# Branch A's gates and projection woven into the linear attention in 32 pieces, its results kept in DRAM

**Profiler page.** The page is one execution under the profiler, slowest core; times in us unless marked ns, Lnnn a source line. Parts: engine busy times, 40 slices in busy tenths (PEclk is TensorE's granted clock), DMA queues, the critical chain, the costliest instruction groups (busy, mean ns, idle before and its releaser), DMA issues. The chain is left out here.

```text
span 1532.3 us, 16068 instructions
## 1 busy us (share of the span) xinstructions
PE 1266.8 (83%) x5968; PEld 936.5 (61%) x5968; DVE 719.9 (47%) x1079; ACT 462.4 (30%) x653; POOL 141.1 (9%) x148
## 2 busy tenths in 40 slices
PE   5999888788895575679999997999369999999950
PEld 4888666576673545546666665787256666666630
DVE  4411144545445847721111211523657676767735
ACT  4421244535333132211111111432035444444400
POOL 0000000000000000000000000000023334344410
PEclk9999999899997656789999999899569999999985
DMA  5210200010000000021111101511627888899708
GB/s 192 72 39 1 61 28 17 28 44 1 28 1 0 1 0 1 1 82 42 41 41 41 61 21 46 219 69 55 278 90 305 326 328 337 332 352 352 296 31 329
DMA packets 38070, 175.85 MB, mean 115 GB/s; under 512 B 8689, under 2 KB 8962, under 8 KB 23426
## 3 DMA queue, kind: packets, MB, share of 16 engines
q1 hardware_dynamic: 26498, 149.95, 25.9%
q0 software_dynamic: 9216, 16.80, 3.0%
q10 hardware_dynamic: 2304, 8.39, 1.4%
HBM read 166.72 MB, written 25.17 MB: 125 GB/s over the span
## 5 line engine op out<-in xcount | busy, mean ns | idle before, releaser
L1865 DVE TENSOR_TENSOR wguL<-wgu,wguH 128x2048 fp32r<-128x2048 f32 x64 | 145.8, 2281 | 3.1 <-ACT wguH L1825 3.0
L1825 ACT CAST wguH<-wgu 128x2048 fp32r<-128x2048 f32 x64 | 118.7, 1904 | 26.8 <-PEq L1442 26.8
L1654 PE MATMUL ps<-wdn,avT 128*128 128x512 f32 x256 | 117.0, 600 | 1.9 <-DVE avT L1876 1.9
L1766 PE MATMUL ps<-wguH,hgH 128*128 128x512 f32 x256 | 113.7, 444 | 4.7 <-DVE hgL L1871 4.7
L1082 PE MATMUL ps<-hH,wH 128*128 128x512 f32 x256 | 106.1, 414 | 0.0
L1146 DVE TENSOR_TENSOR m<-gs,ps 128x512 f32<-128x512 f32 x16 | 11.0, 687 | 202.3 <-ACT gs L1115 202.3
L1766 PE MATMUL ps<-wguL,hgH 128*128 128x512 f32 x256 | 101.1, 395 | 0.0
L1766 PE MATMUL ps<-wguH,hgL 128*128 128x512 f32 x256 | 101.0, 394 | 0.0
L1082 PE MATMUL ps<-hL,wH 128*128 128x512 f32 x256 | 99.7, 389 | 0.0
L1082 PE MATMUL ps<-hH,wL 128*128 128x512 f32 x256 | 99.7, 389 | 0.0
L1115 ACT ACTIVATE gs<-ps 128x1024 f32<-128x1024 f32 x16 | 16.4, 1024 | 220.3 <-PE ps L1082 220.3
(11 more groups left out here) (305 smaller groups left out, 2481.9 us busy)
## 6 DMA issues: line engine op xcount, KB each, us to landing
wgu<-in_w_gate SPq DMA_DIRECT2D x32, 1024.0 KB, 8.7
wgu<-in_w_up SPq DMA_DIRECT2D x32, 1024.0 KB, 12.5
wdn<-in_w_down SPq DMA_DIRECT2D x32, 1024.0 KB, 7.1
wd<-in_wd SPq DMA_DIRECT2D x8, 1536.0 KB, 6.4
xin<-in_x SPq DMA_DIRECT2D x16, 512.0 KB, 3.4
w_raw<-in_wqk SPq DMA_DIRECT2D x6, 1024.0 KB, 4.9
wv_raw<-in_wv SPq DMA_DIRECT2D x2, 2048.0 KB, 9.0
h_rows<-h ACTq DMA_DIRECT2D x8, 512.0 KB, 2.6
```

What stands on the lines that cost most here:

```text
L1654: mm = pe.matmul(ps[:, 5 + n, :], avT[u][:, c, :], wdn[w][:, c, n * HALF:(n + 1) * HALF], start=(c == 0), stop=(c == 1))
L1766: mm = pe.matmul(ps[:, 2 + u, :], x[u][:, k, :], m[:, :, k, :], start=(k == 0 and n == 0), stop=(k == KD - 1 and n == 2))
L1825: nc.scalar.copy(wguH[w % 2][:, :, ks, :], wgu[w][:, :, ks, :]).then_inc(wguH_ready, 1)
L1865: nc.vector.tensor_tensor(wguL[w][:, :, ks, :], wgu[w][:, :, ks, :], wguH[w % 2][:, :, ks, :].bitcast(F32), ALU.subtract).then_inc(wguL_re ...
```

**Starting point.**

| what | value |
|---|---|
| median of 3 runs | 1540.48 us (1537.7 to 1544.27) |
| the profiled execution's own time | 1534.28 us |
| its span | 1532.3 us |
| PE busy | 1266.8 us (83%) |
| DVE busy | 719.9 us (47%) |
| ACT busy | 462.4 us (30%) |
| mean granted TensorE clock | 0.901 |
| the two pairs of the linear attention | about 470 to 654 us |
| gates and branch projections | about 661 to 945 us |
| experts | about 1150 to 1485 us |

**Reference program.**

```python
h = rms_norm(x, norm_mix_gain)
a_q, a_k, a_v, b_q, b_k, b_v, b_r, b_lr, gate_cols = split(h @ w_in)
y_a = chunk_band_attention(a_q, a_k, a_v, ...)                       # 8 heads
log_a = log_sigmoid(b_lr @ b_gate_up + b_gate_bias) / 16
o_b = gla_chunked(b_q, b_k, b_v, log_a)                              # 4 heads
y_b = rms_norm(o_b, b_out_gain) * silu(b_r)
g_a, g_b = split(sigmoid(gate_cols), 2)
merged = g_a * (y_a @ proj_a) + g_b * (y_b @ proj_b)
x = x + merged @ w_out
h = rms_norm(x, norm_ffn_gain)
x = x + hier_moe(h, ...)     # per expert e: (silu(h @ w_gate[e]) * (h @ w_up[e])) @ w_down[e]
```

**Patch.** The column blocks of branch A (gates and projection, 8 blocks of two halves, each half a gate product and a branch product) make 32 chunks. They are issued on PE between the steps of the linear attention: 19 slots per pair, of which three (SKIP) hold none. ACT and DVE get the matching splits, sigmoids and products. To make room, the levels use one set of four banks, the state product and the transposes one bank each; the chunks use banks 6 and 7. The values of branch B and its output gates are written to DRAM in the projection stage and read back tile by tile; branch A's gated results go to DRAM too and are added after. The later stage then holds branch B alone and loads half of `wout`, the first rows of x and the router's weights beside it. In the experts the loops of all engines are written out, and POOL gathers into three buffers with indices read in place.

```diff
+SKIP = (3, 11, 18)
...
+        def load_block(sp, n):
+            b, k = n // KD, n % KD
+            if n >= 2:
+                sp.wait_ge(branch_psum, 2 * n - 2)
+            sp.dma_start(gw[n % 2][:, 0:KD * P], wd[k][:, b * KD * P:(b + 1) * KD * P]).then_inc(gw_in[n % 2], 16)
...
+            sp.dma_start(gw[n % 2][:, KD * P:], wd[k][:, base:base + A_W]).then_inc(gw_in[n % 2], 16)
+        def gate_products(pe, j, bank, free):
+            n, half = j // 2, j % 2
+            if half == 0:
+                pe.wait_ge(gwL_ready, n + 1)
+            if free > 0:
+                pe.wait_ge(gs_ready, free)
+            for k in range(KD):
+                piece = slice(k * P, (k + 1) * P)
+                for m, (w, h) in enumerate(((gwH, hH), (gwH, hL), (gwL, hH))):
+                    mm = pe.matmul(ps[:, bank, :], w[n % 2][:, piece], h[:, k, half * HALF:(half + 1) * HALF],
+                                   start=(k == 0 and m == 0), stop=(k == KD - 1 and m == 2))
+            mm.then_inc(gate_psum, 1)
+        def branch_products(pe, j, src, bank, free):
+            n, half = j // 2, j % 2
+            if half == 0:
+                pe.wait_ge(gw_in[n % 2], n // 2 * 32 + 32)
+            if free > 0:
+                pe.wait_ge(m_done, free)
+            for k in range(A_W // P):
+                mm = pe.matmul(ps[:, bank, :], gw[n % 2][:, (KD + k) * P:(KD + k + 1) * P],
+                               src[:, k, half * HALF:(half + 1) * HALF], start=(k == 0), stop=(k == A_W // P - 1))
+            mm.then_inc(branch_psum, 1)
+        def high_gates(act, n):
+            act.wait_ge(gw_in[n % 2], n // 2 * 32 + 32)
+            if n >= 2:
+                act.wait_ge(branch_psum, 2 * n - 2)
+            nc.scalar.copy(gwH[n % 2][:], gw[n % 2][:, 0:KD * P]).then_inc(gwH_ready, 1)
+        def low_gates(dve, n):
+            dve.wait_ge(gwH_ready, n + 1)
+            nc.vector.tensor_tensor(gwL[n % 2][:], gw[n % 2][:, 0:KD * P], gwH[n % 2][:].bitcast(F32),
+                                    ALU.subtract).then_inc(gwL_ready, 1)
+        def sigmoid(act, j, bank):
+            act.wait_ge(gate_psum, j + 1)
+            if j >= 2:
+                act.wait_ge(m_done, j - 1)
+            nc.scalar.activation(gs[j % 2][:], ps[:, bank, :], ACT.Sigmoid).then_inc(gs_ready, 1)
...
+                    for g, kept in ((1, vb), (2, rs)):
+                        for t in range(T):
+                            sp.wait_ge(v_taken, g * T + t + 1)
+                            sp.dma_start(y_t[t][:, (g - 1) * HALF:g * HALF], kept[:, t, :]).then_inc(spilled, 16)
...
+            vbt = [at(f"vbt{u}", [P, 2 * P], F32, 96 + u) for u in range(2)]
+            rst = [at(f"rst{u}", [P, 2 * P], F32, 98 + u) for u in range(2)]
+            vr_in = [sem(f"vr_in{u}") for u in range(2)]
+            SLOTS = 3 + LEVELS + T
+            chunk_at, c = {}, 0
+            for slot in range(B_PAIRS * SLOTS):
+                if slot % SLOTS not in SKIP and c < 4 * KD:
+                    chunk_at[slot] = c
+                    c += 1
+            assert c == 4 * KD
...
+            def fill_pe(pe, slot):
+                if slot in chunk_at:
+                    c = chunk_at[slot]
+                    j = c // 2
+                    if c % 2 == 0:
+                        gate_products(pe, j, 6, j)
+                    else:
+                        branch_products(pe, j, yaT, 7, j)
+            def fill_act(act, slot):
+                if slot in chunk_at:
+                    c = chunk_at[slot]
+                    if c % 2 == 0:
+                        sigmoid(act, c // 2, 6)
+                    elif c % 4 == 1:
+                        high_gates(act, c // 4 + 1)
+            def fill_dve(dve, slot):
+                if slot in chunk_at:
+                    c = chunk_at[slot]
+                    j = c // 2
+                    if c % 4 == 2:
+                        low_gates(dve, c // 4 + 1)
+                    if c % 2 == 1:
+                        dve.wait_ge(gs_ready, j + 1)
+                        dve.wait_ge(branch_psum, j + 1)
+                        if j >= 2:
+                            dve.wait_ge(m_moved[j % 2], j // 2 * 16)
+                        nc.vector.tensor_tensor(mo[j % 2][:], gs[j % 2][:], ps[:, 7, :], ALU.mult).then_inc(m_done, 1)
+            def fill_sp(sp, slot):
+                if chunk_at.get(slot, 0) % 4 == 3:
+                    load_block(sp, chunk_at[slot] // 4 + 2)
+                c = chunk_at.get(slot - 3, 0)
+                if c % 2 == 1:
+                    j = c // 2
+                    sp.wait_ge(m_done, j + 1)
+                    sp.dma_start(y_t[T + j // 2][:, (j % 2) * HALF:(j % 2 + 1) * HALF],
+                                 mo[j % 2][:]).then_inc(m_moved[j % 2], 16)
             with nc.Block() as block:
+                @block.sync
+                def _(sp):
+                    def load_tile(n):
+                        p, t = n // T, n % T
+                        if n >= 2:
+                            sp.wait_ge(u_psum, n - 1)
+                            sp.wait_ge(yb_ready, n + 1)
+                        cols = slice(p * 2 * P, (p + 1) * 2 * P)
+                        sp.dma_start(vbt[n % 2][:], y_t[t][:, cols]).then_inc(vr_in[n % 2], 16)
+                        sp.dma_start(rst[n % 2][:], y_t[t][:, HALF + p * 2 * P:HALF + (p + 1) * 2 * P]).then_inc(vr_in[n % 2], 16)
+                    for n in range(2):
+                        load_tile(n)
+                    for slot in range(B_PAIRS * SLOTS + 3):
+                        fill_sp(sp, slot)
+                        p, t = slot // SLOTS, slot % SLOTS - 3 - LEVELS
+                        if t >= 0 and p * T + t + 2 < B_PAIRS * T:
+                            load_tile(p * T + t + 2)
...
+                        fill_pe(pe, p * SLOTS)
                         pe.wait_ge(decay_ready, p + 1)
...
                         mm.then_inc(cum_psum, 1)
+                        fill_pe(pe, p * SLOTS + 1)
                         pe.wait_ge(kd_ready, p + 1)
...
+                        fill_pe(pe, p * SLOTS + 2)
                         for l in range(LEVELS):
                             pe.wait_ge(lev_ready, p * LEVELS + l + 1)
...
-                            if l >= 2:
-                                pe.wait_ge(att_part, p * LEVELS + l - 1)
+                            if l >= 1:
+                                pe.wait_ge(att_part, p * LEVELS + l)
...
-                                mm = pe.matmul(ps[:, (l % 2) * 4 + n // 4, (n % 4) * P:(n % 4 + 1) * P],
+                                mm = pe.matmul(ps[:, n // 4, (n % 4) * P:(n % 4 + 1) * P],
...
                             mm.then_inc(lev_psum, 1)
+                            fill_pe(pe, p * SLOTS + 3 + l)
...
+                                pe.wait_ge(vr_in[t % 2], (p * T + t) // 2 * 32 + 32)
...
-                                    mm = pe.matmul(o[h], att[:, h * T + t, :], vb[:, t, bass.ds(p * 2 * P + h * P, P)],
+                                    mm = pe.matmul(o[h], att[:, h * T + t, :], vbt[t % 2][:, h * P:(h + 1) * P],
...
-                                pe.matmul(ps[:, 4 + t % 2, 0:2 * P], kdT[:, t, :], vb[:, t, bass.ds(p * 2 * P, 2 * P)],
+                                pe.matmul(ps[:, 4, 0:2 * P], kdT[:, t, :], vbt[t % 2][:],
                                           start=True, stop=True).then_inc(u_psum, 1)
...
+                            if t < T:
+                                fill_pe(pe, p * SLOTS + 3 + LEVELS + t)
...
+                        fill_act(act, p * SLOTS)
+                        fill_act(act, p * SLOTS + 1)
                         act.wait_ge(kd_psum, p + 1)
                         nc.scalar.copy(kdT[:], two(4).rearrange("p (t c) -> p t c", c=P)).then_inc(kdT_ready, 1)
                         for l in range(1, LEVELS):
                             act.wait_ge(diff_ready, p * NL + l)
                             nc.scalar.activation(ef[l % 2][:], df[l % 2][:], ACT.Exp).then_inc(exp_ready, 1)
+                            if l >= 2:
+                                fill_act(act, p * SLOTS + l)
                         for t in range(T):
+                            fill_act(act, p * SLOTS + 8 + t)
...
+                            fill_dve(dve, p * SLOTS + 1 + l)
                             take(l - 1)
                             dve.wait_ge(att_part, p * LEVELS + l)
                         take(LEVELS - 1)
                         for t in range(T + 1):
+                            fill_dve(dve, p * SLOTS + 9 + t)
...
+            @block.tensor
+            def _(pe):
+                for j in range(2 * KD, 4 * KD):
+                    u = j % 2
+                    gate_products(pe, j, 2 * u, j - 1)
+                    branch_products(pe, j, ybT, 2 * u + 1, j - 1)
+            @block.scalar
+            def _(act):
+                for n in range(KD, 2 * KD):
+                    sigmoid(act, 2 * n, 0)
```

(161 more changed lines are left out.)

180 lines of the change are left out of this document (32 added, 148 removed).

**Forecast.** PE was taken to bound the gates stage but not the linear attention, where it waits for DVE. The sum -142 + 60 - 7 - 6 - 12 = -107 us took 1540.5 to about 1434; predicted 1437 us, range 1412 to 1475.

**Outcome.** The edit saved 5.8% of the run time.

The changed kernel took 1452.99 us (median of 4 runs, 1449.86 to 1455.19) against 1542.38 us before (median of 4 runs, the three of the table ahead and one more): a ratio of 0.9416, with a 95% interval of 0.9387 to 0.9445. The profiled execution took 1454.12 us, its span is 1452.3 us.

The account below looks back on a forecast made before the run.

Parts of the forecast that it names:

- Halving the gates stage: Gates and branch projections: half of the full stage, 16 gate and 16 branch products, moves out, 142 us less.
- The idle stretch ahead of it and the earlier loads of the output weights: Between pairs and gates, PE's 7 us standstill goes; half the output weights already being there gives 6 us more.
- What the pairs grow by: Linear attention: 122 us per pair against 92, so 60 us more for both.
- uncovered waits: Linear attention pairs: 15 us per pair for waits no chunk covers, from the head and the single set of banks.
- the filled PE would hold the full clock: Linear attention pairs: PE filled with chunks runs at full clock as in the gates, 107 us of work per pair.
- the way by DRAM: Writes and reads by way of DRAM fall where the DMA share is 0.00 to 0.10 and cost nothing.
- The experts: Experts stage: most of PE's 16.1 us of waits for gathered rows goes, counted as 12 us less.
- The strongest way to a slower kernel: Pairs: chunks and steps wait in order at PE's lower clock, ending near 1658 us; chance of slower 0.03.

**Why the prediction was right in direction and main cause, and 16 us too low.**

The prediction was 1437 us with a range of 1412 to 1475; measured were 1452.99 us. Its sum said 107 us less (1434 us; the 3 us between are not explained in it); the medians show 89 us and the traces 80 us.

**The main cause is the weaving.** With the 32 chunks (the gate and branch products) of branch A taken out of the gaps of the linear attention and set together behind it, everything else kept, the kernel took 1547.88 us, 94.9 us more than woven and a ratio of 1.0065 to the kernel before. In the traces the pairs and the chunks one after the other take 207.5 + 142.5 = 350.0 us, woven 256.1 us. Two things give the gain, and both show in the windows. PE was idle for 71.7 us of the pairs before (183.6 us less 111.9 us busy) and is idle for 29.3 us of them now (256.1 less 226.8): 42 us. And PE's busy time in them grew by 114.9 us only, for chunks that take 142.5 us by themselves, as the granted clock rose from 0.62 and 0.68 to 0.97 and 0.95: 28 us. Together these are 70 us (183.6 + 142.5 less 256.1). The other 24 of the 94 us are the price of the room for the chunks, which the kernel with the chunks apart pays in its pairs and gets nothing for. A level's matmuls, 3.79 us at half clock, now take 2.06 us. DVE set the pace of the levels before: one came every 5.56 us, whether its matmuls had taken 2.49 or 3.78 us. So the faster clock alone would have brought little there; it pays because the time it frees is filled.

**Halving the gates stage: right.** Moving the chunks out was to take 142 us off it, and it fell from 287.0 to 143.8 us. The idle stretch ahead of it and the earlier loads of the output weights, 13 us expected, gave 6.7 + 5.2 + 3.1 = 15.0 us.

**What the pairs grow by: mis-sized.** The forecast of 122 us per pair, 60 us more for both, was made of 107 us of PE work at full clock and 15 us of uncovered waits. Measured were 126.9 and 129.2 us, 72.5 us more. The waits were sized right: PE was idle for 15.1 and 14.1 us. The work was not: PE was busy for 111.8 and 115.1 us, 12.8 us more for both. The step that failed is that the filled PE would hold the full clock, as in the gates stage (0.99); it held 0.97 and 0.95. Five of the 16 gate products took 7.3 to 7.4 us, where one at full clock takes 5.7 us, and the first matmuls of the second pair took 3.70 us where those of the first took 2.02 us: some 10 us together.

Part of the idle time, 9.5 us, lay in ACT's order, which the forecast did not look at. In the token tiles each gate product waited for the sigmoid of the one before, queued on ACT behind a tile's normalisation and a table load of 1.28 us, and the product behind the last of these waits, 2.12 us, ran partly at half clock in both pairs (7.4 us). With ACT's part issued one step earlier, the pairs took 246.1 us and the kernel 1443.4 us. That is 123 us a pair, near the forecast, but made of less idle time (21.6 us for both in place of 30) and of more work (224.5 us in place of 214). The Trainium skill, page "ScalarE: Activation LUTs", section "What ACT_TABLE_LOAD costs", gives 1283 ns for the load and 1380 ns for a drain besides. The trace agrees on the load; a drain is not seen in it, as the square root ahead ended at 568.02 us, the load ran from 568.04 to 569.32 us and the sigmoid began at 569.33 us. So a switch costs 1.3 us here.

**The price of the room: partly overlooked.** Making room in PSUM and SBUF for the chunks, with nothing woven in, costs 24 us in the pairs (207.5 us against 183.6 us). Giving the levels their two sets of banks back took 12.8 us off that. The prediction said that the way by DRAM costs nothing; without the weaving, 9.2 us of waits for these rows show in the pairs, and 2.8 us once the levels have two sets of banks again. In the woven kernel no such wait is among its rows; that the chunks cover it, and that the price therefore did not add to the forecast in full, is an inference. With most of the chunks' matmuls left out, the pairs still took 223.3 us: 39.7 of the 72.5 us of growth stay with about a sixth of the chunks' PE work.

**The experts: wrong.** Of 16.1 us of waits for gathered rows 12 us were to go; the stage fell by 2.1 us, 12.2 us of waits stayed, and with that part of the change undone the stage took 352.9 us against 351.9 us. The step that failed took the third buffer for an earlier gather. POOL issues in order, and the changed loop has the gather of three experts ahead behind the scatter that waits for the current output, so it leaves POOL 10.1 us ahead of its rows' use (median), where it was 8.8 us before: little more than the copies of the indices is saved. With the two swapped it leaves 19.0 us ahead, the stage took 342.2 us and the waits were gone. The times of that kernel, 1442.96 to 1449.11 us, are too scattered to show it.

**Left out of the sum:** 5.6 us ahead of the first pair. The low-rank product ahead of the pairs starts 3.2 us later: 1.2 us were lost earlier, and it stands behind an idle time of 3.52 us in place of 1.59 us for a DVE result that now follows a split of the chunks' first weights, and its first 5 us ran at half clock.

**The strongest way to a slower kernel did not come about.** It had chunks and steps waiting for one another with PE at the lower clock throughout. The chunks waited for one another at six places only (9.5 us), and the filled PE held 0.95 of the clock or more.

**What to carry to other kernels.**

Look for PE's idle time in a stage that another engine paces, and for independent matmul work in a stage that PE paces; price the move by the idle time that is filled, plus the busy time that a higher clock gives back, less the banks and buffers that it takes from the paced stage. When work is woven in, follow every small part of it on the other engines as well: each sits in an in-order queue, and a sigmoid or a gather placed behind a wait that it does not need gives back part of the gain, 10 us here in each case. A third gather buffer, with the loops written out, brought about 1 us here until the instruction that fills it was also issued earlier.

**What was not expected of the hardware.**

PE's granted clock followed short gaps that came again and again: in the levels of the first pair with one set of banks and no chunks, PE worked 3.79 us and waited 2.72 us in turn, and stayed at the lower level (0.50), though no gap in this stretch was over 2.72 us:

```profile
500.88:532.00 31.12, 18.93 (x160) 17.57 (x160) 24.14 (x25) 5.29 (x5) 0.00 (x0) 0.50 0.00 1
```

The levels of the second pair had the same gaps, and the matmuls of three of their seven took 3.1 to 3.6 us, so they were partly at full clock. In the woven kernel a gap of 2.21 us ahead of one gate product did no harm, since the product behind it took 5.7 us, which is full speed, while behind another of 2.12 us it took 7.35 us, partly at half clock. The length of one gap does not settle the clock.
